# Two sums in memory for the scattered rows of the expert blocks

**Profiler page.** How to read it: one execution, slowest core, us unless ns; L and a number is a source line. 1 busy time by engine, 2 the same in 40 slices (tenths; PEclk the granted TensorE clock), 3 DMA queues, 4 the chain that set the end, 5 groups by cost and what they waited for, 6 DMA issues and landing times.

```text
span 2109.4 us, 27594 instructions
## 1 busy us (share of the span) xinstructions
PE 1928.7 (91%) x8296; PEld 1275.7 (60%) x8297; DVE 1125.6 (53%) x1925; ACT 811.5 (38%) x1369; POOL 457.9 (22%) x402
## 2 busy tenths in 40 slices
PE   5999999987998999999999979999999999999970
PEld 3464556564564458876673447777767777777750
DVE  6784526124453242105222667777767776777746
ACT  3014424233343102226002036666656566666542
POOL 7300001001001330000006113233323333333333
PEclk9999999999999999999999989999999999999995
DMA  6210000000024113121102189999999999999964
GB/s 202 80 40 21 1 21 21 0 1 1 1 100 160 40 40 120 60 105 40 40 11 110 60 342 369 373 328 355 371 374 332 369 335 352 368 334 329 348 163 166
DMA packets 100732, 363.03 MB, mean 172 GB/s; under 512 B 13644, under 2 KB 43456, under 8 KB 75712
## 3 DMA queue, kind: packets, MB, share of 16 engines
q1 hardware_dynamic: 77632, 278.33, 33.8%
q0 software_dynamic: 21888, 79.70, 14.8%
q10 hardware_dynamic: 1152, 4.19, 0.5%
HBM read 301.38 MB, written 60.82 MB: 172 GB/s over the span
## 4 chain that ended last, share of the span: by engine, by line
PE 60%; DMA 23%; DVE 5%; ACT 4%; issue 4%; POOL 1%; SPq 1%; POOLq 1%; DVEq 0%; ACTq 0%
DMA acc<-arena,idx_out 21%; PE psum L852 13%; PE psum L1189 7%; PE psum L1006 5%; PE psum L1209 4%; PE psum L1053 4%; PE psum L908 4%; PE psum L881 3%; PE psum L1104 3%; PE psum L940 3%; PE psum L1042 3%; PE psum L825 3%; PE psum L1083 2%; PE psum L1097 1%; PE psum L1065 1%
## 5 line engine op out<-in xcount | busy, mean ns | idle before, releaser
L1956 DVE TENSOR_TENSOR gu_lo<-gu_w,gu_hi 128x1024 fp32r<-128x1024 f32 x296 | 342.7, 1220 | 166.2 <-ACT gu_hi L1508 166.2
L1508 ACT CAST gu_hi<-gu_w 128x1024 fp32r<-128x1024 f32 x296 | 288.9, 1058 | 34.6 <-DVE arena L1858 32.9
L852 PE MATMUL psum<-arena 128*128 128x512 f32 (+1 forms) x640 | 282.7, 602 | 9.4 <-issue 3.2
L1209 PE MATMUL psum<-arena 128*128 128x512 f32 x592 | 273.7, 605 | 1.2 <-ACT arena L1531 1.2
L1189 PE MATMUL psum<-gu_hi,xgT_hi 128*128 128x512 f32 x592 | 239.4, 404 | 2.1 <-DVE xgT_lo L1946 2.1
L1189 PE MATMUL psum<-gu_lo,xgT_hi 128*128 128x512 f32 x592 | 232.5, 393 | 0.0
L1189 PE MATMUL psum<-gu_hi,xgT_lo 128*128 128x512 f32 x592 | 230.9, 390 | 0.0
L852 PEld LDWEIGHTS psum<-arena 128*128 128x128 f32 (+1 forms) x640 | 120.3, 190 | 163.8 <-issue 159.2
L1538 ACT COPY arena<-psum 128x1024 f32<-128x1024 f32 x74 | 75.1, 1015 | 289.0 <-PE psum L1209 160.4
L1643 DVE TENSOR_REDUCE negm<-psum 128x1 f32<-128x256 f32 (+7 forms) x128 | 84.1, 673 | 186.4 <-PE psum L912 186.2
L1209 PEld LDWEIGHTS psum<-arena 128*128 128x128 f32 x592 | 106.4, 189 | 109.1 <-issue 106.2
(11 more groups left out here) (264 smaller groups left out, 2888.7 us busy)
## 6 DMA issues: line engine op xcount, KB each, us to landing
gu_w<-in_exp_wg SPq DMA_DIRECT2D x65, 1024.0 KB
gu_w<-in_exp_wu SPq DMA_DIRECT2D x65, 1024.0 KB, 8.9
arena<-in_exp_wd SPq DMA_DIRECT2D x65, 1024.0 KB, 9.1
h_res<-arena SPq DMA_DIRECT2D x16, 512.0 KB, 2.6
arena<-h_res SPq DMA_DIRECT2D x16, 512.0 KB, 7.5
arena<-in_xkv SPq DMA_DIRECT2D x8, 1024.0 KB, 7.5
arena<-in_w_in SPq DMA_DIRECT2D x12, 512.0 KB, 6.1
arena<-in_x SPq DMA_DIRECT2D x8, 512.0 KB, 5.7
```

The source lines that it names most:

```text
L852: mm = nc.tensor.matmul(dst[0:m, HALF * half:HALF * half + HALF], w[:, k, c0:c0 + m], hT[:, k, HALF * half:HALF * half + HALF], start=(k = ...
L1209: mm = nc.tensor.matmul(wide[1][:, HALF * c:HALF * c + HALF], hT_exp[:, b, k, :], wd_w[b][:, k, HALF * c:HALF * c + HALF], start=(k == 0), ...
L1508: nc.scalar.copy(gu_hi[b][:, q // 2, U * (q % 2):U * (q % 2) + U], gu_w[b][:, q // 2, U * (q % 2):U * (q % 2) + U]).then_inc(gu_rounded, 1)
L1956: nc.vector.tensor_tensor(gu_lo[b][:, q // 2, cols_q], gu_w[b][:, q // 2, cols_q], gu_hi[b][:, q // 2, cols_q].bitcast(F32), ALU.subtract) ...
```

**Timings so far.**

| | before |
|---|---|
| median of 3 runs | 2110.32 us (2107.08 to 2111.03) |
| profiled execution, its time | 2111.14 us |
| profiled execution, span | 2109.4 us |
| granted TensorE clock, mean | 0.967 |
| PE (TensorE) busy | 1928.7 us, 91% |
| DVE (VectorE) busy | 1125.6 us, 53% |
| ACT (ScalarE) busy | 811.5 us, 38% |
| POOL (GpSimd) busy | 457.9 us, 22% |
| on the chain that ended last: DMA `acc<-arena,idx_out` | 21% of the span |

**Reference program.**

```python
def expert_block(args):
    rows, g, e = args
    xb = x_pad[rows]
    hb = jax.nn.silu(xb @ wg[e]) * (xb @ wu[e])
    return (hb @ wd[e]) * g[:, None]
...
routed = jnp.zeros((t + 1, d), h.dtype).at[buf_tok].add(yb.reshape(npad, d))[:t]
shared = (jax.nn.silu(xf @ sg) * (xf @ su)) @ sd
...
h = layer_norm(DEEPNORM_ALPHA * h + ff, ln3_g[l], ln3_b[l])
```

**Patch.** A second array `acc1` in device memory takes the scatters of blocks with b = 1; those with b = 0 go to `acc` as before. Each has a semaphore and an index column of its own. `acc1` is filled with zeros ahead of the expert stage, by 9 DMAs of 128x1024 on GpSimd's queue. Ahead of the last layer norm both arrays are loaded, and VectorE adds them, tile by tile.

```diff
@@ -159,6 +159,9 @@
     x_item = {w: IT_X + n for n, w in enumerate(X_ORDER)}
     IT_ROUTE = IT_X + 16
     IT_SH = IT_ROUTE + 1
+
+    acc1 = nc.dram_tensor("acc1", (S + P, D), F32, kind="Internal").ap()
+    accs = (acc, acc1)
 
     with ExitStack() as ctx:
         def sb(name, shape, dt=F32):
@@ -389,7 +392,9 @@
         gu_rounded, gu_split = sem("gu_rounded"), sem("gu_split")
         gu_full, silu_done, h_ready = sem("gu_full"), sem("silu_done"), sem("h_ready")
         ht_full, ht_copied = sem("ht_full"), sem("ht_copied")
-        y_full, y_ready, scattered = sem("y_full"), sem("y_ready"), sem("scattered")
+        y_full, y_ready = sem("y_full"), sem("y_ready")
+        scattered = [sem(f"scattered{n}") for n in range(2)]
+        acc1_loaded, acc1_zeroed = [sem(f"acc1_loaded{t}") for t in range(NT)], sem("acc1_zeroed")
         moe_setup, moe_step = sem("moe_setup"), sem("moe_step")
         idx_moved = sem("idx_moved")
         pool_pace, sp_pace, out_scale = sem("pool_pace"), sem("sp_pace"), sem("out_scale")
@@ -647,11 +652,15 @@
             sp.sem_inc(sp_pace, 1)
 
             load_gb("ln3_g", "ln3_b")
-            sp.wait_ge(scattered, 32 * last_turn + 64)
+            sp.wait_ge(scattered[0], 16 * last_turn + 32)
+            sp.sem_inc(sp_pace, 1)
+            sp.wait_ge(scattered[1], 16 * last_turn + 32)
             sp.sem_inc(sp_pace, 1)
             sp.wait_ge(gu_split, 2 * GU_PARTS * last_turn + 2 * GU_PARTS)
             for t in range(NT):
                 sp.dma_start(xnorm["3"][:, t, :], acc_dram[t]).then_inc(x_loaded[t], 16)
+                sp.dma_start(yT_flat.rearrange("p (t d) -> p t d", t=NT)[:, t, :],
+                             acc1[P * t:P * t + P, :]).then_inc(acc1_loaded[t], 16)
             for t in range(NT):
                 sp.wait_ge(res_ready, NT * 3 + t + 1)
                 sp.dma_start(out_dram[t], xnorm["3"][:, t, :]).then_inc(out_stored, 16)
@@ -750,10 +759,12 @@
 
 
             pool.wait_ge(moe_setup, 1)
-            pool.dma_start(h_table[S:S + P, :], y_exp[:, 0, :]).then_inc(scattered, 16)
-            pool.wait_ge(scattered, 16)
-            pool.dma_start(acc[S:S + P, :], y_exp[:, 0, :]).then_inc(scattered, 16)
-            pool.wait_ge(scattered, 32)
+            pool.dma_start(h_table[S:S + P, :], y_exp[:, 0, :]).then_inc(scattered[0], 16)
+            pool.dma_start(acc[S:S + P, :], y_exp[:, 0, :]).then_inc(scattered[1], 16)
+            for t in range(NT + 1):
+                pool.dma_start(acc1[P * t:P * t + P, :], y_exp[:, 0, :]).then_inc(acc1_zeroed, 16)
+            pool.wait_ge(scattered[0], 16)
+            pool.wait_ge(scattered[1], 16)
             pool.wait_ge(h_stored, 16 * NT)
 
             def gather_rows(b, at, moved):
@@ -771,6 +782,7 @@
                     pool.wait_ge(xt_full, 2)
                 gather_rows(j % 2, slice(2 * (j // 2), 2 * (j // 2) + 1), j + 1)
             pool.wait_ge(acc_stored, 16 * NT)
+            pool.wait_ge(acc1_zeroed, 16 * NT + 16)
             last_turn = pool.value_load(table[0:1, TURNS:TURNS + 1], min_val=MIN_TURNS - 1, max_val=MAX_TURNS - 1)
 
             def gather_ahead(b, i, moved):
@@ -783,15 +795,15 @@
 
             def scatter_rows(b, i, moved):
 
-                pool.wait_ge(scattered, 32 * i + 16 * b + 32)
+                pool.wait_ge(scattered[b], 16 * i + 16)
                 pool.sem_inc(pool_pace, 1)
-                nc.gpsimd.tensor_copy(idx_out[:, :], frame[:, b, bass.ds(2 * i, 1)]).then_inc(idx_moved, 1)
+                nc.gpsimd.tensor_copy(idx_out[:, b:b + 1], frame[:, b, bass.ds(2 * i, 1)]).then_inc(idx_moved, 1)
                 pool.wait_ge(idx_moved, moved)
                 pool.sem_inc(pool_pace, 1)
                 pool.wait_ge(y_ready, 2 * i + b + 2)
                 pool.sem_inc(pool_pace, 1)
-                pool.indirect_dma_start(acc[:, :], bass.IndirectOffsetOnAxis(ap=idx_out[:, :], axis=0),
-                                        y_exp[:, b, :], None, compute_op=ALU.add).then_inc(scattered, 16)
+                pool.indirect_dma_start(accs[b][:, :], bass.IndirectOffsetOnAxis(ap=idx_out[:, b:b + 1], axis=0),
+                                        y_exp[:, b, :], None, compute_op=ALU.add).then_inc(scattered[b], 16)
 
             gather_ahead(0, 0, 4)
             with pool.Fori(0, last_turn) as i:
@@ -801,7 +813,9 @@
                 scatter_rows(1, i, 4 * i + 8)
             scatter_rows(0, last_turn, 4 * last_turn + 5)
             scatter_rows(1, last_turn, 4 * last_turn + 6)
-            pool.wait_ge(scattered, 32 * last_turn + 64)
+            pool.wait_ge(scattered[0], 16 * last_turn + 32)
+            pool.sem_inc(pool_pace, 1)
+            pool.wait_ge(scattered[1], 16 * last_turn + 32)
             pool.sem_inc(pool_pace, 1)
             pool.wait_ge(gathered[0], 16 * last_turn + 32)
             pool.sem_inc(pool_pace, 1)
@@ -1534,7 +1548,7 @@
             def output_rows(b, i):
 
                 act.wait_ge(y_full, 2 * i + b + 1)
-                act.wait_ge(scattered, 32 * i + 16 * b + 16)
+                act.wait_ge(scattered[b], 16 * i + 16)
                 nc.scalar.copy(y_exp[:, b, :], wide[1]).then_inc(y_ready, 1)
 
             def next_weights(b, i):
@@ -2001,6 +2015,8 @@
             for t in range(NT + 2):
                 if t < NT:
                     dve.wait_ge(x_loaded[t], 64)
+                    dve.wait_ge(acc1_loaded[t], 16)
+                    link(nc.vector.tensor_tensor(x[:, t, :], x[:, t, :], yT_flat[:, U * t:U * t + U], ALU.add))
                     for h in range(2):
                         last = nc.vector.bn_stats(stats[:, t, h, :], x[:, t, HALF * h:HALF * h + HALF])
                     link(last)
```

More of the change, by code:

```diff
@@ L447, in build @@
         frame = w_ring[:, 2, 0:4 * 64].rearrange("p (n c) -> p n c", n=2)
-        idx_in, idx_out = sb("idx_in", [P, 2], I32), sb("idx_out", [P, 1], I32)
+        idx_in, idx_out = sb("idx_in", [P, 2], I32), sb("idx_out", [P, 2], I32)
         nbias = xneg.rearrange("p n t -> p (n t)")
```

**Forecast.** TensorE was taken to bound the expert blocks and VectorE the last layer norm. Terms: -4 (scatter chain) - 6 (stage end) + 11 (layer norm) + 6 (zeroing) = +7 us, 2117 us, range 2102 to 2131 us.

**After the run.** The edit cost 0.99% of the run time.

The changed kernel takes 2129.56 us (median of 4 runs, 2127.89 to 2131.57), beside 2108.7 us for the kernel before on the same chip (median of 4 runs; 2110.32 us was that of the first three). The ratio is 1.0099, 95% interval 1.008 to 1.0118: 21 us slower.

What follows compares the result with a forecast made beforehand.

Steps and rivals of the forecast that it cites:

- The zeroing: Start of the expert stage: zeroing the second sum is 13.4 us of transfer, partly hidden under routing work, counted as +6 us.
- TensorE sets the pace in the expert stage: Expert blocks: TensorE is the bound, busy 98.98 of 100 us in its least busy stretch before the stage runs out.
- the freed chain of scatters: Expert stage: splitting the sum frees the scatters' chain, returning at most TensorE's idle time, some 4 us in all.
- a rival that ScalarE's copy of y: Expert blocks: copy awaiting a landed scatter holds TensorE back; freed, 0.25 us a block, 18 us, near 2099 us; faster 0.22.
- The end of the stage: After the last expert matmul: the last scatter, no longer in line behind another, starts at once, saving about 6 us.
- The last layer norm: Kernel's end, paced by VectorE: eight more additions add 9.8 us, the second load about 1 us, +11 us in the sum.

**Why the prediction was right in its direction and short in its size.**

**The main cause.** The kernel became 21 us slower chiefly because 4.7 MB of zeros for the second sum are written at the start of the expert stage. With the zeros written early in the attention part, and all else of the change kept, the kernel took 2112.5 us in place of 2129.6: 17.1 us by the medians, some 15 us by the ratios to the kernel before. The second cause is the longer last layer norm, 13.6 us in the traces. What the change was forecast to free, waits for scatters, gives back 6 to 9 us: 8.5 us in the traces, 6.5 us by the median of the kernel with two sums whose scatters were again issued one at a time.

**The zeroing: the term that was mis-sized.** The prediction took its transfer at 13.4 us, said that it "hides partly under routing work", and counted 6 us. It cost 17.1 us by the medians and 18.7 us in the stretch from the transpose of the block numbers to the first expert matmul (46.7 us against 28.0 with the zeros early). So it cost more than its own transfer, where the prediction had more than half of that hidden. The windows of the kernel before show why: from 1225 to 1245 us, where TensorE was busy 2.36 and 4.21 of 10 us, the DMA engines were at 0.78 and 1.01 of their time with 301 and 421 GB/s. Here TensorE has its longest wait for rows, 4.4 us (nine later ones come to 2.9 us together), so a transfer more there is time. The prediction asked whether the other engines had work to do, and not whether the DMA engines had room.

The cost has two parts. With the same zeroing at the same place, but in ScalarE's queue and without a wait ahead of the gathers, the kernel took 2123.2 us: 10.7 us over the run with the zeros early. That is near the transfer itself: 4.72 MB at the 422 GB/s of that stretch is 11.2 us. The other 6.3 us go with standing ahead of the first gather in GpSimd's own queue: issue to transposes took 26.2 us there, 15.6 us with the zeros in the other queue, 8.2 us in the kernel before. In those 26.2 us GpSimd's queue moved 4.90 MB, though the gather itself is 0.5 MB; in the 15.6 us it moved 0.59 MB, beside 4.47 MB in ScalarE's queue. The Trainium skill, "DMA: Bandwidth & Descriptors", states in the section "Queues, rings and completion order" that each DMA engine goes round the queues that have work, a packet at a time, and in the section "Two DMAs through the same engine are not ordered" that within one queue of one DMA engine descriptors start in order. The traces agree with both, by these 4.90 and 0.59 MB: the gather in the same queue came after the zeros, and the one in another queue shared with them. The two sizes are rougher than their digits: they come from one pair of runs, the source of the zeros and the place of one wait differed too, and by the ratios to the kernel before they are 8.6 and 6.5 us.

Issuing the zeros behind the first three gathers, in the same queue, gained nothing (2132.0 us): the first expert matmul came after 28.6 us, but the expert stage took 808.9 us in place of 790.3. GpSimd stood for 34.6 us until the zeros had landed before it issued the fourth gather, and TensorE waited 15.9 us for its rows.

**TensorE sets the pace in the expert stage: right.** The prediction gave at most 4 us for the freed chain of scatters, since TensorE was idle only about 1 us in 100. From the first to the last expert matmul the changed kernel took 790.3 us against 794.1: 3.8 us. With the two sums kept and the scatters again issued one at a time it took 793.1 us. The tempting reading was that of the page of the profile, where scatters were 21% of the chain that ended last, and of the 370.7 us that GpSimd waited for them. Neither was a measure of what their removal returns. The prediction named as a rival that ScalarE's copy of y, which waits for a landed scatter, holds TensorE back by a hidden 0.25 us a block, 18 us in all. These stretches refute it: it is 0.05 us a block. And what TensorE did feel came mostly by another way than y. In the kernel before it waited 2.9 us in nine short waits for gathered rows, since GpSimd, which issues gathers and scatters in one line, issued a gather only after its wait for a scatter: one scatter at 1754.4 us, behind 6.1 us of waiting for the one before, the gather at 1757.3 us, and its rows 0.45 us late for TensorE at 1768.3 us. These nine waits are gone after the change, and with the scatters again issued one at a time five of them, 1.9 us, are back. ScalarE's 128.6 us of waiting for scatters shows in no wait of TensorE.

**The end of the stage: right, a little less.** Forecast 6 us, since the last scatter no longer waits for the one before it; measured 4.7 us (15.9 to 11.2 us from the last expert matmul to the last scatter), and 4.4 us when the scatters were put back in line. The forecast had the last y copied at about 2046.4 us; the trace has it copied at 2047.7 us, and after the change the scatter still starts 0.8 us behind the copy.

**The last layer norm: right in kind, 2.6 us short.** Forecast 11 us, 9.8 for eight additions and 1 for the second load; measured 13.6. Without the additions, but with both loads, the stretch took 53.9 us against 63.7 with them and 50.1 before: 9.8 us for the additions, as forecast, and 3.8 us for the loads, where 1 us was forecast. VectorE sets the pace here, but for the first three tiles it is the loads: with the additions left out it still waited 1.31 and 0.82 us for the second and the third tile, and the first began 5.1 us after the first load's issue, against 3.5 before. That the additions come to the forecast figure is in part chance: they hide some 1.9 us of the waits for loads, and one of them took 3.39 us in place of 1.23, beside an addition on GpSimd.

**The sum.** Forecast -4 - 6 + 11 + 6 = +7 us; measured in the traces -3.8 - 4.7 + 13.6 + 16.4 = +21.5 us, where the start's 16.4 us are 18.7 for the zeros less 2.3 us that GpSimd's other stores gave back. The start makes 10.4 of the 14.5 us between the two sums.

**What to carry to other kernels.**

Work that needs only a free moment of the DMA engines should be placed by the DMA row of the profile, not by program order: 4.7 MB of zeros cost 17 us at the start of the expert stage, next to the first weights, and no time that the runs can show in the attention part, where the DMA row reads 0 (the kernel with the zeros there took 3.3 us more than the one before; 13.6 us of the last layer norm, less 8.5 for the scatters and 2.3 at the start, make 2.8). A long total of waits, or a large share of the chain, tells which resource is in line, not what its removal returns; within the stage the bound is the idle time of the engine that does the work, here 1 us in 100. And a second accumulator has a price at both ends, to be set against the wait it removes: it must be cleared and it must be added.

**What the runs showed of the hardware.**

In the last layer norm a VectorE instruction on 128x1 elements with two inputs (line 2032) takes either 0.16 or 2.33 us. From the changed kernel's timeline of VectorE and GpSimd:

```profile
2096.84 0.16 DVE L2031 RECIPROCAL rstd<-rstd 128x1 f32<-128x1 f32 x1
2097.01 2.34 POOL L828 TENSOR_TENSOR arena<-arena,gb 128x1024 f32<-128x1024 f32 x1 [3.88 <-DVE arena L2027]
2097.03 2.33 DVE L2032 SCALAR_TENSOR_TENSOR xneg<-mv,rstd 128x1 f32<-128x1 f32 x1
2099.28 1.21 DVE L2019 TENSOR_TENSOR arena<-arena 128x1024 f32<-128x1024 f32 x1
```

It ends when GpSimd's addition ends, though it does not depend on it. At 2078.37 us the same instruction began 0.05 us ahead of GpSimd's addition and took 0.16 us, and then VectorE's addition, 1.23 us elsewhere, met it and took 3.39 us. A statistics instruction, which has one input, did not stretch: in the kernel before, one pair beside GpSimd's addition took 1.28 us, as elsewhere. The Trainium skill, "SBUF — State Buffer", section "SBUF: two separate sides", says that VectorE and GpSimd share a port pair, that the one that starts first holds it for its whole instruction, and that this concerns VectorE's instructions with two inputs in SBUF beside a GpSimd instruction that reads SBUF (and its two-port modes); the trace agrees, with 2.33 us in place of 0.16. Before the change and after it this stall comes with six of the eight tiles, about 2.2 us each or 13 us in all, more than the 9.8 us of the new additions. No run here took it away.
